# Two pieces of work moved off VectorE and GpSimd at the ends of two stages of an encoder trunk

## The diff under test

At the end of the first ConvFFN ScalarE rounds the two key/value weight tiles as soon as the last product of the stage is done, ahead of the last `round_y` and the four `round_down`; GpSimd subtracts to make their low parts, where VectorE did so between `rest_down` and `add_x`. VectorE waits for these two before it makes the low parts of the next two tiles. In the final norm GpSimd adds six tiles of squares, not seven; TensorE takes the seventh as a second matmul into each of the five row sums.

```diff
--- before.py
+++ after.py
@@ -1035,12 +1035,8 @@
                 for h in range(12, 16):
                     add_half(h, n, 0)
                 rest_down(2, e)
-                if not last:
-                    rest_tile(v, t0 + 4 * PLAIN)
                 add_x(v, 0, u0 + 17)
                 rest_down(3, e)
-                if not last:
-                    rest_tile(v, t0 + 4 * PLAIN + 1)
                 add_x(v, 1, u0 + 18)
                 b = 17
                 for m in range(8):
@@ -1053,6 +1049,7 @@
                 if nextvec is not None:
                     rest_x(v, 7, nextvec, nextx)
                 if not last:
+                    v.wait_ge(lo_done, t0 + 4 * PLAIN + 2)
                     rest_tile(v, t0 + 4 * PLAIN + 2)
                     rest_tile(v, t0 + 4 * PLAIN + 3)
 
@@ -1264,15 +1261,13 @@
             step(NIT - 1, 0, final=True)
             value_taps(NIT - 1, 0)
             round_y(1, 0, NIT - 1, 0)
-            round_y(0, 1, NIT - 1, 0)
-            round_down(0, NIT - 1)
-            round_down(1, NIT - 1)
             if not last:
                 act.wait_ge(product, PRODUCTS * (L + 1))
-            for c in range(2, 4):
+                for j in range(2):
+                    round_tile(act, t0 + 4 * PLAIN + j)
+            round_y(0, 1, NIT - 1, 0)
+            for c in range(4):
                 round_down(c, NIT - 1)
-                if not last:
-                    round_tile(act, t0 + 4 * PLAIN + c - 2)
             b = 17
             for m in range(8 if nextnorm is not None else 0):
                 act.wait_ge(free, u0 + b + m + 1)
@@ -1285,7 +1280,7 @@
             for m in range(2, 8 if nextnorm is not None else 0):
                 square_x(act, m, nextnorm)
 
-        def ffn_pool(pool, L):
+        def ffn_pool(pool, L, last):
             u0 = U_F[L]
 
             def gather(jj, i0, i):
@@ -1347,6 +1342,9 @@
             for i0 in range(PLAIN, NIT):
                 step(i0, 0, first=i0 == PLAIN, final=i0 == NIT - 1)
             gather_blocks(1, NIT - 1, 0)
+            if not last:
+                for j in range(2):
+                    rest_tile(pool, T_F[L] + 4 * PLAIN + j)
 
         def conv_loads(sp, L):
 
@@ -1948,23 +1946,25 @@
                                       XN[:, k, 128 * t:128 * t + 128], ident[:, :])
                 return mm
 
-            def sum_rows(src, bank, ts):
+            def sum_rows(parts, bank, ts):
                 for t in ts:
-                    mm = pe.matmul(PS[:, bank, 400 + t:401 + t], src[:, 128 * t:128 * t + 128], ones[:, 0:1],
-                                   start=True, stop=True)
+                    for a, src in enumerate(parts):
+                        mm = pe.matmul(PS[:, bank, 400 + t:401 + t], src[:, 128 * t:128 * t + 128], ones[:, 0:1],
+                                       start=a == 0, stop=a == len(parts) - 1)
                 return mm.then_inc(s_stat, 1)
 
             pe.wait_ge(free, U_Y - 3)
             turn(0, range(KT - 1))
             pe.wait_ge(free, U_Y - 2)
             turn(1, range(KT - 1))
-            pe.wait_ge(ss_done, (KT + 1) * 3 + KT)
+            pe.wait_ge(ss_done, (KT + 1) * 3 + KT - 1)
+            pe.wait_ge(sq_done, KT * 3 + KT - 1)
             pe.wait_ge(free, U_Y)
-            sum_rows(SS, END_BANK, range(TT))
+            sum_rows([SS, SQ[:, (KT - 2) % 2, :]], END_BANK, range(TT))
             pe.wait_ge(last_sq, 1)
-            sum_rows(SQ[:, (KT - 1) % 2, :], FIRST_BANK, [0])
+            sum_rows([SQ[:, (KT - 1) % 2, :]], FIRST_BANK, [0])
             turn(0, [KT - 1]).then_inc(full, 1)
-            sum_rows(SQ[:, (KT - 1) % 2, :], END_BANK - 1, range(1, TT))
+            sum_rows([SQ[:, (KT - 1) % 2, :]], END_BANK - 1, range(1, TT))
             turn(1, [KT - 1]).then_inc(full, 1)
             pe.wait_ge(rt_sq, RC[4] + 1)
             turn(2, range(KT)).then_inc(full, 1)
@@ -2883,16 +2883,16 @@
         @block.gpsimd
         def _(pool):
             front_pool(pool)
-            ffn_pool(pool, 0)
+            ffn_pool(pool, 0, False)
             clear_sums(pool, 2)
             clear_sums(pool, 3)
             att_pool(pool)
             with pool.Fori(0, 2) as i:
                 for k in range(4):
                     add_squares(pool, k, 3, i)
-            ffn_pool(pool, 1)
+            ffn_pool(pool, 1, True)
             clear_sums(pool, 4)
-            for k in range(KT - 1):
+            for k in range(KT - 2):
                 add_squares(pool, k, 4)
 
         @block.scalar
```

## The program it belongs to

```python
def conv_ffn(h, buf, w_up, conv_w, conv_b, w_down):
    ...
    y = (jax.nn.silu(g) * val) @ w_down
    return y, ue[:, -(CONV_W - 1):]

x = x + y                                  # after the first ConvFFN
kv = rmsnorm(x, norm_kv) @ w_kv            # shared keys and values, 1024 x 256
...
y = rmsnorm(x, norm_final)                 # the end: x * rsqrt(mean(x * x) + eps) * g
```

## Where the time went without the edit

| | us |
|---|---|
| median of 3 runs | 1418.37 (1416.9 to 1419.99) |
| profiled execution | 1417.21 |
| its span in the profile | 1415.1 |
| TensorE (PE) busy | 1383.9 (98%) |
| VectorE (DVE) busy | 1032.8 (73%) |
| ScalarE (ACT) busy | 670.6 (47%) |
| GpSimd (POOL) busy | 267.0 (19%) |
| share of the final chain: PE | 92% |
| share of the final chain: DVE | 5% |
| share of the final chain: POOL | 1% |

### One profiled run, no edit

How to read it: one execution, slowest core, us unless ns; L and a number is a source line. 1 busy time by engine, 2 the same in 40 slices (tenths; PEclk the granted TensorE clock), 3 DMA queues, 4 the chain that set the end, 5 groups by cost and what they waited for, 6 DMA issues and landing times.

```text
span 1415.1 us, 26061 instructions
## 1 busy us (share of the span) xinstructions
PE 1383.9 (98%) x9705; PEld 1338.7 (95%) x9705; DVE 1032.8 (73%) x1655; ACT 670.6 (47%) x1193; POOL 267.0 (19%) x328
## 2 busy tenths in 40 slices
PE   7999999999989999999999999999999999999998
PEld 6999999999989999999999996899989999999997
DVE  4358776648878887877888747338879778778875
ACT  5145454434445444444445349234436444444545
POOL 1014210121211111111110125131212121211113
PEclk9999999999999999999999999999999999999999
DMA  6421334420657777777734310130657777677722
GB/s 235 136 77 46 110 122 153 151 90 31 172 131 183 179 177 179 163 179 175 166 113 115 98 54 2 44 119 31 163 128 178 179 179 171 170 177 179 174 58 101
DMA packets 131736, 186.88 MB, mean 132 GB/s; under 512 B 12854, under 2 KB 77676, under 8 KB 131388
## 3 DMA queue, kind: packets, MB, share of 16 engines
q1 hardware_dynamic: 111392, 148.05, 32.4%
q0 software_dynamic: 20160, 37.76, 16.8%
q10 hardware_dynamic: 108, 0.03, 0.0%
HBM read 155.57 MB, written 11.95 MB: 118 GB/s over the span
## 4 chain that ended last, share of the span: by engine, by line
PE 92%; DVE 5%; issue 1%; ACT 1%; DMA 1%; POOL 1%; POOLq 0%; SPq 0%; DVEq 0%; ACTq 0%
PE ps L620 31%; PE ps L414 20%; PE ps L612 16%; PE ps L2515 8%; PE ps L425 4%; PE ps L594 2%; PE ps L439 1%; PE ps L1579 1%; PE ps L2560 1%; DVE x_res L878 1%; POOL sum_sq L533 1%; PE ps L2573 1%; PE ps L2603 1%; PE ps L1655 1%; PE ps L1612 1%
## 5 line engine op out<-in xcount | busy, mean ns | idle before, releaser
L620 PE MATMUL ps<-x_sums_hi,w_sums_hi 128*128 128x320 f32 x1008 | 312.2, 310 | 6.5 <-issue 5.3
L620 PE MATMUL ps<-x_sums_hi,w_sums_lo 128*128 128x320 f32 x1008 | 312.3, 310 | 0.0
L620 PE MATMUL ps<-x_sums_lo,w_sums_hi 128*128 128x320 f32 x1008 | 312.1, 310 | 0.0
L620 PEld LDWEIGHTS ps<-x_sums_hi,w_sums_hi 128*128 128x128 f32 x1008 | 189.9, 188 | 8.0 <-issue 8.0
L620 PEld LDWEIGHTS ps<-x_sums_lo,w_sums_hi 128*128 128x128 f32 x1008 | 189.9, 188 | 0.0
L620 PEld LDWEIGHTS ps<-x_sums_hi,w_sums_lo 128*128 128x128 f32 x1008 | 189.8, 188 | 0.0
L612 PE MATMUL ps<-gated_hi,d_hi 128*128 128x320 f32 x576 | 178.7, 310 | 4.9 <-DVE x_res L878 2.6
L612 PE MATMUL ps<-gated_lo,d_hi 128*128 128x320 f32 x576 | 177.9, 309 | 0.0
L612 PE MATMUL ps<-gated_hi,d_lo 128*128 128x320 f32 x576 | 177.5, 308 | 0.0
L878 DVE TENSOR_TENSOR x_res<-x_res,ps 128x320 f32<-128x320 f32 x288 | 134.9, 483 | 57.7 <-PE ps L612 57.6
L1073 ACT ACTIVATE conv_out<-up_rows,conv_taps 128x656 f32<-128x656 f32 x88 | 82.2, 936 | 190.8 <-DVE up_rows L871 100.9
(11 more groups left out here) (305 smaller groups left out, 2826.0 us busy)
## 6 DMA issues: line engine op xcount, KB each, us to landing
w_sums_raw<-in_w_quarters_dram SPq DMA_DIRECT2D x108, 512.0 KB, 4.5
d_raw_in_lo<-in_ffn_w_down_dram SPq DMA_DIRECT2D x80, 256.0 KB, 2.9
w_sums_raw<-in_w_quarters_dram POOLq DMA_DIRECT2D x36, 512.0 KB, 6.4
w_sums_raw<-w_sums_raw POOLq DMA_DIRECT2D x72, 256.0 KB, 4.4
w_raw<-in_gla_w_in_dram SPq DMA_DIRECT2D x12, 1024.0 KB, 6.1
w_sums_raw<-in_w_quarters_dram SPq DMA_DIRECT2D x36, 256.0 KB, 3.2
w_raw<-in_ffn_w_up_dram SPq DMA_DIRECT2D x8, 1024.0 KB, 5.1
seq_states<-in_state_gla_dram SPq DMA_DIRECT2D x4, 1024.0 KB, 5.3
```

The costliest lines, as they stand in the source:

```text
L620: mm = pe.matmul(PS[:, bank(L, b), 0:HALF], w[q][:, slot, k, :], o[:, x, k, :], start=(start and k == 0 and a == 0), stop=(k == KH - 1 and ...
```

## Forecast, written ahead of the run

The prediction took the kernel as bound by TensorE, so only its waits counted. Gains of 1.2 (VectorE's chain) + 0.9 (clock) + 0.2 (final norm) = 2.3 us gave 1416.0 us, range 1413.3 to 1418.3.

## On the chip

Run time stayed within half a per cent, up by 0.3%.

The change made the kernel slower: 1424.52 us against 1418.68 (medians of 20 runs each), ratio 1.003, 95% interval 1.002 to 1.0041; the quotient of the two medians is 1.0041, the upper end of that interval. The runs of the changed kernel fall into two groups: 13 of the 20 lie between 1423.41 and 1427.69 us, five between 1418.67 and 1420.16; of the 20 before, 17 lie between 1416.79 and 1420.05. The profiled execution took 1426.46 us.

A forecast was written before the change was run, and what follows sets the result against it.

The forecast's parts named there:

- GpSimd has over 15 us for its two tiles.: End of the first ConvFFN: GpSimd has over 15 us for the two low parts it takes over; no cost was counted.
- VectorE's chain gets about 1.4 us shorter without the second subtraction.: End of the first ConvFFN: the add at 751.37 starts 1.4 us sooner; the product goes on about 1.2 us sooner.
- the first subtraction saved nothing: End of the first ConvFFN: dropping it saves nothing, as VectorE's 0.85 us wait for the last high part would only grow.
- A kept clock behind the shorter stall gives back 1.7 us, half counted.: After the key/value stall: 0.7 us instead of 1.89 may keep the clock up, somewhat over one half likely, hence about 0.9.
- Of the final norm's 1.28 us about 0.2 is left.: Final norm: TensorE's 1.28 us wait for GpSimd goes, but transposes until about 1402.6 and 20 matmuls leave about 0.2 us.
- The way to the other side.: Query weights' earlier load delays the last down weights by some 4 us, giving about 1421.5 us; chance of slower 0.06.

## Afterwards

### Why the prediction was wrong

The forecast was 1416.0 us, somewhat faster; measured were 1424.52 against 1418.68. **The main cause: GpSimd's two subtractions are not free beside VectorE.** A VectorE operation that reads two tensors from SBUF waited until the running GpSimd instruction was done: a low part went from 0.81 to 1.82 us and the gate product from 0.68 to 2.83, 3.16 us on the chain that frees TensorE's banks. TensorE then stood 2.99 us, and in the profiled run its clock fell to half (1.2 GHz, 0.50 over 5.84 us) behind that stall. With everything else of the change kept and only these subtractions back on VectorE, the two operations took 0.82 and 0.69 us and the time was 1419.37 us, ratio 1.0007 (0.9995 to 1.002).

Step by step:

- *"GpSimd has over 15 us for its two tiles."* This step failed. As a deadline it holds: GpSimd was done by 743.95, and the key/value product began at 766.42. But it was the only question asked of GpSimd; what its instructions do to VectorE meanwhile had no term in the sum, and it was 3.16 us. When GpSimd was started later, the wait moved to the low parts of x (2.53 and 2.30 us instead of 0.87) and the time was 1420.01; when its work was cut into sixteen instructions, the wait fell to about 1.3 us in all. The Trainium skill states such a hold in SBUF — State Buffer, section "SBUF: two separate sides": the port pair that the two engines share is "an **exclusive lock**, not a bandwidth split", held for a whole instruction, and a VectorE operation with two SBUF inputs needs it against a GpSimd operation that reads SBUF. These traces agree: the adds with one operand in PSUM kept their 0.81 us beside the same GpSimd work, and sixteen short instructions held VectorE far less than two long ones.
- *VectorE's chain gets about 1.4 us shorter without the second subtraction.* Right, and the first subtraction saved nothing, as forecast, since the wait for the last high part grew from 0.85 to 1.02 us: the step from the last low part of the down weights to the next add shrank from 2.10 to 0.61 us. With the first part of the change alone (the early roundings and GpSimd's subtractions, the final norm as before), and the clock kept, the last x tile was then 1.95 us later all the same: 3.16 lost, 1.5 won, and 0.33 lost where the adds catch up with TensorE, which the forecast had at 0.2.
- *A kept clock behind the shorter stall gives back 1.7 us, half counted.* The chance was fair: behind the shorter stall, 0.9 us where 0.7 was forecast, the clock stayed at 1.00 in all three traces that have it. But the step failed in its size. In the run with the subtractions back on VectorE the clock stayed at full speed (2.4 GHz) through the key/value product, and the stretch from the last x tile's low part to the first rounding behind the query products took 45.07 us instead of 45.24. TensorE met a new wait of 1.0 us there: VectorE's additions of squares, which hang on the same last x tile, were due at that point before as well (the last began at 773.6 us, the row sums at 774.90). The half clock had been hidden behind them. A kept clock is worth only what VectorE leaves of it: what counts is when its additions are through.
- *Of the final norm's 1.28 us about 0.2 is left.* Right in kind, and too small to see in the time: the second part alone (the new row sums) gave a ratio of 0.9998 (0.9987 to 1.0009). From the seventh square to the last output the new sums save 0.3 to 0.44 us when tails of about the same clock are compared: 10.47 us against 10.91 where the clock held longer, 12.00 to 12.11 in four traces against 12.40 in one where it fell sooner.
- *The way to the other side.* The forecast of a slower case named the load of query weights. It was not that: the load was issued at 753.46 us, once the last chunk of down weights had been issued, and from the start of the last half add to the rounding behind that chunk the time was 2.94 us (752.55 to 755.49), against 3.15 before (745.46 to 748.61); no trace shows the 4 us of delay that were forecast. The case that came was not on the list.

Of the median's 5.8 us the wait itself is the smaller part. In the trace of the first part alone, whose clock kept, the stretch up to the last x tile was 1.95 us longer than before. In the trace of the whole change the half clock behind the stall added 2.2 us to that stretch (36.18 against 33.96 us), and a further fall behind the row sums added 1.2 us to the next one (46.41 against 45.15). The clock does not fall each time: the same 2.99 us were followed by a granted clock of 0.50 in one trace (matmuls 0.27 us apart) and of 1.00 in another. But it is not chance alone. Each run has its mean granted clock on record: 16 of the 25 runs of the two kernels whose traces have the stall of 3 us have 0.989 or less, 4 of the 46 of the other four changed kernels, and none of 46 of the kernel before, most of which have 0.992. The 13 slow runs of the whole change are all among the 16, and its five fastest have 0.993 to 0.995. From 0.992 to 0.989 is 0.003 of 1420 us, so by estimate some 4 us of the median are the clock; the rounding of these figures leaves that uncertain by more than 1 us, and where in a run that has no trace the clock fell stays open.

### What to carry to other kernels

Before work goes from VectorE to GpSimd, list the VectorE operations that will run beside it: in these runs those that read two SBUF tensors waited for the whole GpSimd instruction, which read two itself, and those with an operand in PSUM did not. If the overlap can't be avoided, cut GpSimd's work into short instructions and put it beside the operations that read PSUM, and count its added overhead; here neither the later start (1420.01 us) nor the small pieces (1420.84) came below the kernel before. And before a stall or a half clock on TensorE is priced, follow what TensorE meets next: here another of VectorE's results was due at the same moment, and took the gain.

### What the runs showed of the hardware that was not expected

- One engine made another wait for whole instructions though no data passed between the operations: GpSimd's two subtractions of 128x1024 held VectorE 3.16 us (3.1 in the later place); in sixteen pieces they took 9.47 us instead of 5.35 and held it about 1.3 us.
- It seems to go the other way as well. In the kernel before, VectorE's square of the last tile began at 1401.61 us, just ahead of GpSimd's last addition at 1401.69; that addition took 2.14 us where those just before it took 1.54 to 1.59. With the first part of the change alone it was the same (1404.82 and 1404.91, 2.14 us). No run moved the square away to test it.
- The same stall need not bring the same clock: behind 2.99 us it fell to 0.50 in one trace and stayed at 1.00 in another; behind 1.89 us it fell in three traces (to 0.61 over 2.8 us, 0.66 and 0.78 over 5), behind 1.7 us it stayed in one, behind 0.9 us in three. The tail's last 25 transposes took 4.47 us in two traces and 5.1 to 5.5 in five, with the old sums and with the new.
